# Gate and up of 18 of 22 feature chunks as seven block products instead of eight

**Profiler page.** How to read it: one execution, slowest core, us unless ns; L and a number is a source line. 1 busy time by engine, 2 the same in 40 slices (tenths; PEclk the granted TensorE clock), 3 DMA queues, 4 the chain that set the end, 5 groups by cost and what they waited for, 6 DMA issues and landing times.

```text
span 1336.9 us, 24040 instructions
## 1 busy us (share of the span) xinstructions
PE 1295.0 (97%) x9474; PEld 1244.8 (93%) x9474; DVE 749.0 (56%) x1152; ACT 507.5 (38%) x892; POOL 146.2 (11%) x154
## 2 busy tenths in 40 slices
PE   7987989999999999999999999999999999999998
PEld 6876668999999999999999988999899999999998
DVE  5888765745553355556654343588555543555522
ACT  7333453253332234333434434732433422334311
POOL 3970002500000000003200000034000000000000
PEclk9998999999999999999999999999999999999999
DMA  6547111442333223333222221223332322322332
GB/s 180 122 65 142 33 38 32 121 120 79 94 99 101 69 81 91 94 103 87 49 80 50 64 61 55 66 81 95 111 88 84 112 87 69 94 87 85 111 94 68
DMA packets 231688, 115.06 MB, mean 86 GB/s; under 512 B 34564, under 2 KB 228568, under 8 KB 231592
## 3 DMA queue, kind: packets, MB, share of 16 engines
q1 hardware_dynamic: 229208, 113.46, 30.8%
q10 hardware_dynamic: 2416, 0.70, 0.4%
HBM read 107.77 MB, written 7.38 MB: 86 GB/s over the span
## 4 chain that ended last, share of the span: by engine, by line
PE 81%; DVE 7%; ACT 4%; issue 3%; DMA 2%; POOL 1%; SPq 1%; ACTq 0%; DVEq 0%; POOLq 0%
PE ps L1921 23%; PE ps L1924 17%; PE ps L1922 11%; PE ps L2465 11%; PE ps L316 5%; PE ps L785 4%; PE ps L1060 1%; DVE wlo L645 1%; DMA s_u<-u_scratch 1%; DMA wraw<-in_w_gate 1%; PE ps L2741 1%; PE ps L2628 1%; PE ps L2603 1%; ACT at_p L1312 0%; PE ps L978 0%
## 5 line engine op out<-in xcount | busy, mean ns | idle before, releaser
L1921 PE MATMUL ps<-xx,whi 128*128 128x364 f32 x1408 | 349.1, 328 | 3.5 <-DVE wlo L275 3.5
L1924 PE MATMUL ps<-xx,wlo 128*128 128x272 f32 x1408 | 287.7, 285 | 0.0
L1924 PEld LDWEIGHTS ps<-xx,wlo 128*128 128x128 f32 x1408 | 248.8, 188 | 0.0
L1922 PE MATMUL ps<-xx,whi 128*128 128x360 f32 x704 | 230.7, 328 | 0.0
L1921 PEld LDWEIGHTS ps<-xx,whi 128*128 128x128 f32 x1408 | 217.4, 188 | 4.3 <-issue 2.2
L2122 DVE TENSOR_TENSOR low<-ps,low 128x544 f32<-128x544 f32 x88 | 63.8, 725 | 216.0 <-ACT low L2159 216.0
L275 DVE TENSOR_TENSOR wlo<-wraw,whi 128x1024 fp32r<-128x1024 f32 (+1 forms) x118 | 164.4, 1393 | 13.1 <-ACT whi L270 12.7
L2158 ACT COPY low<-ps 128x184 f32<-128x184 f32 x112 | 35.1, 313 | 347.3 <-PE ps L1924 347.3
L270 ACT CAST whi<-wraw 128x1024 fp32r<-128x1024 f32 (+1 forms) x118 | 135.4, 1148 | 39.4 <-PE ps L316 32.1
L1922 PEld LDWEIGHTS ps<-xx,whi 128*128 128x128 f32 x704 | 132.1, 188 | 0.0
L1921 PE MATMUL ps<-hx,whi 128*128 128x364 f32 x528 | 130.3, 327 | 0.0
(11 more groups left out here) (568 smaller groups left out, 2189.5 us busy)
## 6 DMA issues: line engine op xcount, KB each, us to landing
wraw<-in_w_gate SPq DMA_DIRECT2D x88, 256.0 KB, 3.0
wraw<-in_w_up SPq DMA_DIRECT2D x88, 256.0 KB, 3.1
wraw<-in_w_down SPq DMA_DIRECT2D x32, 384.0 KB, 3.7
wraw<-in_w_in_odd SPq DMA_DIRECT2D x48, 256.0 KB, 3.1
wraw<-in_w_down SPq DMA_DIRECT2D x32, 320.0 KB, 3.1
wraw<-in_w_in_even SPq DMA_DIRECT2D x20, 256.0 KB, 4.3
wraw<-in_w_out_odd SPq DMA_DIRECT2D x16, 256.0 KB, 3.0
ev_xs<-in_x_prompt SPq DMA_DIRECT2D x4, 512.0 KB, 6.6
```

What stands on the lines that cost most here:

```text
L1921: pe.matmul(K.ps[:, 2 * s + h, 0:WIDE], K.whi[s][:, k, :], a[:, k, h * WIDE:(h + 1) * WIDE], start=first, stop=False)
L1922: pe.matmul(K.ps[:, 4 + s, 0:2 * T - 2 * WIDE], K.whi[s][:, k, :], a[:, k, 2 * WIDE:2 * T], start=first, stop=last)
L1924: ins = pe.matmul(K.ps[:, 2 * s + h, 0:HT], K.wlo[s][:, k, :], a[:, k, h * WIDE:h * WIDE + HT], start=False, stop=last)
```

**Timings so far.**

- median of 3 runs: 1340.29 us
- span of the profiled execution: 1336.9 us
- PE busy: 1295.0 us (97%)
- DVE busy: 749.0 us (56%)
- ACT busy: 507.5 us (38%)
- POOL busy: 146.2 us (11%)
- share of the chain that ended last: PE, DVE, ACT: 81%, 7%, 4%
- mean DMA rate: 86 GB/s
- granted TensorE clock in 40 slices: nine tenths or more in all but the fourth slice, there 0.8

**Computes.**

```python
D_MODEL = 1024
D_FF = -(-8 * D_MODEL // (3 * 256)) * 256      # 2816

def swiglu(h, wg, wu, wd):
    return (jax.nn.silu(h @ wg) * (h @ wu)) @ wd

yp = yp + swiglu(rmsnorm(yp, norm_ffn[layer]), w_gate[layer], w_up[layer], w_down[layer])
ys = ys + swiglu(rmsnorm(ys, norm_ffn[layer]), w_gate[layer], w_up[layer], w_down[layer])
```

**Modification.** Four feature chunks of each layer stay ordinary panels (now plain, six matmuls a row chunk). For each of the other 18, a "unit", the up and gate weights of 1024 x 128 each and x are seen as two by two blocks: weights by up or gate and by row half (512 rows), x by row half and token half. The eight block products become seven, of sums and differences of blocks (Winograd's form). Six of them are split into high and low parts, 4 row chunks x 3 matmuls of 272 columns each; the seventh (number 2) is 4 plain f32 matmuls. Some sums are taken by accumulating in PSUM; ScalarE copies partial results out (a1, v, p5, u3) and VectorE adds them. x is normalised once on VectorE beforehand, and its sums are split once per layer. The weight sums and their splits are made for every unit. Down goes in three groups, of 8, 8 and 6 feature chunks. Only the last group of layer 1 is plain. The loads of mixer 1's constants and states move from the end of mixer 0 to the end of feed forward 0, because the buffers overlap. In all, 36 units over the two layers.

```diff
         sp.wait_ge(S["slo"], 4)
-        odd_loads(K, sp)
...
-            split_wide_hi(K, act, 1, c)
+            split_x_hi(K, act, 1, [c])
...
-            split_wide_lo(K, dve, 1, c)
+            split_x_lo(K, dve, 1, [c])
...
+PLAIN = 4
+UNITS = FC - PLAIN
+HALF = DC // 2
+SEGMENTS = ((0, 8), (8, 16), (16, 22))
+ORDER_OF_PRODUCTS = (1, 2, 6, 5, 7, 3, 4)
+FFN_PANELS = 2 * PLAIN + len(SEGMENTS) * DC
...
+        def load_unit(u):
+            if u == 1:
+                panel_ended(sp, 2 * PLAIN - 1)
+            if u >= 2:
+                product_ended(sp, u - 2, 2)
+                low_ready(sp, u - 2, 22)
+            for n, (w, h) in enumerate(((1, 0), (1, 1), (0, 0), (0, 1))):
+                sp.dma_start(block_of(B.raw[u % 2], n), v_in[w][u + PLAIN][:, h * HALF:(h + 1) * HALF, :]).then_inc(S[f"raw{u % 2}"], 16)
+        for q in range(2, 6):
+            load(q)
+        load_unit(0)
+        load(6)
+        load(7)
+        load_unit(1)
+        for n, (a, b) in enumerate(SEGMENTS):
+            u0, u1 = max(a, PLAIN) - PLAIN, b - PLAIN
+            for u in range(u0 + 2, u1):
+                load_unit(u)
+            q0 = 2 * PLAIN + DC * n
+            product_ended(sp, u1 - 1, 1)
+            load(q0)
+            load(q0 + 1)
+            if b < FC:
+                load_unit(u1)
+            for q in range(q0 + 2, q0 + DC):
+                load(q)
+            if b < FC:
+                load_unit(u1 + 1)
         if layer == 0:
+            product_ended(sp, UNITS - 1, 4)
+            odd_loads(K, sp)
             dmas = odd_panel_dmas(K)
             load_panels(K, sp, g_next, lambda s, i: dmas(2 * i + s), 0, 1)
             return
...
+        def three(out, hi, lo, xh, xl, first, last, onto=False):
+            pe.matmul(out, hi, xh, start=first, stop=False, skip_group_check=onto)
+            pe.matmul(out, hi, xl, start=False, stop=False, skip_group_check=onto)
+            return pe.matmul(out, lo, xh, start=False, stop=last, skip_group_check=onto)
+        def plain_panel(q):
+            s = slot(q)
+            pe.wait_ge(K.lo_ready[s], turn(q) + 1)
+            pe.wait_ge(K.acc_free[s], turn(q))
+            for k in range(DC):
+                if q == 0:
+                    pe.wait_ge(sem("x_lo"), DC * norm + k + 1)
+                if q == 1 and k == 2:
+                    if layer:
+                        pe.wait_ge(sem("ml_c_new"), 4)
+                    rms_pe(K, pe, norm)
+                for h in range(2):
+                    t = slice(h * HT, (h + 1) * HT)
+                    ins = three(ps[:, 2 * s + h, 0:HT], K.whi[s][:, k, :], K.wlo[s][:, k, :], K.xh[:, k, t], K.xl[:, k, t],
+                                k == 0, k == DC - 1)
+            ins.then_inc(K.panel_done[s], 1)
...
+        def product(u, j, out, hi, lo, first=False):
+            if u == 0:
+                x_split(pe, j)
+            for k in range(HALF):
+                ins = three(out, hi[:, k, :], lo[:, k, :], B.xh[j][:, k, :], B.xl[j][:, k, :], first and k == 0,
+                            k == HALF - 1, not first)
+            return ins
+        def unit(u):
+            b0, b1, b2 = banks(u)
+            par, s = u % 2, slots[u % 2]
+            low_ready(pe, u, 11)
+            if early(u):
+                taken(pe, last_panels(u))
             else:
-                multiply_wide(K, pe, g_down[half], hx, before)
+                pe.wait_ge(S["silu"], 2 * done(u - 2))
+            product(u, 1, b0, B.h11, B.l11, first=True).then_inc(S["product"], 1)
+            if not early(u):
+                combined(pe, u - 2, "c11")
+            raw_wait(pe, u)
+            if u == 0:
+                x_summed(pe, 4)
+            for k in range(HALF):
+                ins = pe.matmul(b1, block_of(B.raw[par], 1)[:, k, :], B.xb[:, 2, k, :], start=k == 0, stop=k == HALF - 1)
+            ins.then_inc(S["product"], 1)
+            low_ready(pe, u, 24)
+            copied(pe, u, "a1")
+            product(u, 6, b0, B.h24[par][:, 0], B.l24[par][:, 0]).then_inc(S["product"], 1)
+            low_ready(pe, u, 31)
+            if not early(u):
+                combined(pe, u - 2, "c12")
+            product(u, 5, b2, B.h31[s][:, 1], B.l31[s][:, 1], first=True).then_inc(S["product"], 1)
+            copied(pe, u, "v")
+            product(u, 7, b0, B.h31[s][:, 0], B.l31[s][:, 0]).then_inc(S["product"], 1)
+            copied(pe, u, "p5")
+            product(u, 3, b2, B.h24[par][:, 1], B.l24[par][:, 1]).then_inc(S["product"], 1)
+            low_ready(pe, u, 22)
+            copied(pe, u, "u3")
+            product(u, 4, b0, B.h22, B.l22).then_inc(S["product"], 1)
+        for q in range(2 * PLAIN):
+            plain_panel(q)
+        for n, (a, b) in enumerate(SEGMENTS):
+            for u in range(max(a, PLAIN) - PLAIN, b - PLAIN):
+                unit(u)
+            for q in range(2 * PLAIN + DC * n, 2 * PLAIN + DC * (n + 1)):
+                down_panel(q)
+                m = q - (FFN_PANELS - DC)
+                if layer and m >= 5:
+                    for u in range(4 * (m - 5), 4 * (m - 4)):
+                        transpose_unit(pe, u)
...
+        def normed_x(m):
+            if m == 0:
+                dve.wait_ge(sem("rms_ready"), norm)
+                if layer:
+                    dve.wait_ge(sem("ml_out_c"), 256)
+            dve.scalar_tensor_tensor(B.xb[:, 2 * (m // HALF):2 * (m // HALF) + 2, m % HALF, :], halves(K.resid[:, m, :]),
+                                     K.gains[:, norm, m:m + 1], halves(K.rstd[:]), ALU.mult, ALU.mult).then_inc(S["x_sides"], 1)
+        def sum_x(j):
+            b11, b12, b21, b22 = (B.xb[:, n] for n in range(4))
+            if j == 5:
+                x_normed(dve)
+                dve.tensor_tensor(B.t[5][:], b11, b12, ALU.subtract).then_inc(S["x_sides"], 1)
+            elif j == 7:
+                dve.tensor_tensor(B.t[7][:], b22, b12, ALU.subtract).then_inc(S["x_sides"], 1)
+            elif j == 6:
+                x_summed(dve, 7)
+                dve.scalar_tensor_tensor(B.t[6][:], B.t[5][:], -1.0, b22, ALU.mult, ALU.subtract).then_inc(S["x_sides"], 1)
+            else:
+                x_summed(dve, 6)
+                dve.scalar_tensor_tensor(B.t[4], B.t[6][:], -1.0, b21, ALU.mult, ALU.subtract).then_inc(S["x_sides"], 1)
+        def low_x(j):
+            x = {1: B.xb[:, 0], 3: B.xb[:, 3], 4: B.t[4]}.get(j)
+            x_summed(dve, 4)
+            dve.wait_ge(S["xh"], len(XH) * layer + XH.index(j) + 1)
+            dve.tensor_tensor(B.xl[j][:], B.t[j][:] if x is None else x, B.xh[j][:].bitcast(F32), ALU.subtract).then_inc(S["x_sides"], 1)
+        def sums31(u):
+            raw_wait(dve, u)
+            if unit0 + u:
+                low_ready(dve, u - 1, 31)
+            raw = B.raw[u % 2]
+            dve.tensor_tensor(B.s31[:], raw[:, 0:4:3, :], raw[:, 2:3, :].broadcast_to([P, 2, HALF * P]), ALU.add).then_inc(S["sums"], 1)
+        def sum2(u):
+            summed(dve, u, 31)
+            if unit0 + u:
+                low_ready(dve, u - 1, 24)
+            dve.tensor_tensor(B.s24[:, 0, :], B.s31[:, 1, :], B.raw[u % 2][:, 0, :], ALU.add).then_inc(S["sums"], 1)
+        def sum4(u):
+            summed(dve, u, 2)
+            dve.tensor_tensor(B.s24[:, 1, :], B.s24[:, 0, :], B.raw[u % 2][:, 1, :], ALU.add).then_inc(S["sums"], 1)
...
+        def c11(u):
+            product_ended(dve, u, 2)
+            dve.wait_ge(hid_lo, chunk0 + PLAIN + u)
+            copied(dve, u, "a1")
+            dve.tensor_tensor(up[:, 0:HT], banks(u)[1], B.a1[:], ALU.add).then_inc(S["combined"], 1)
+        def c12(u):
+            product_ended(dve, u, 3)
+            copied(dve, u, "v")
+            dve.tensor_tensor(up[:, HT:T], banks(u)[2], B.v[:], ALU.add).then_inc(S["combined"], 1)
+        def c22(u):
+            copied(dve, u, "u3")
+            copied(dve, u, "p5")
+            if u:
+                dve.wait_ge(S["silu"], 2 * done(u - 1))
+            dve.tensor_tensor(gate[:, 0:HT], B.u3[:], B.p5[:], ALU.add).then_inc(S["combined"], 1)
...
+            for u in range(u0, u1):
+                more = u + 1 < u1
+                if more:
+                    sums31(u + 1)
+                if u > u0:
+                    hidden(u - 1)
+                low22(u)
+                if more:
+                    sum2(u + 1)
+                if u > u0:
+                    hidden_low(PLAIN + u - 1)
+                c11(u)
+                if more:
+                    sum4(u + 1)
+                    low31(u + 1)
+                    low11(u + 1)
+                    low24(u + 1)
+                else:
+                    split_lo_of(dve, q0)
+                c22(u)
+                c12(u)
+            hidden(u1 - 1)
+            hidden_low(b - 1)
+            split_lo_of(dve, q0 + 1)
...
+            for u in range(u0, u1):
+                more = u + 1 < u1
+                if u > u0:
+                    silu_lower(u - 1)
+                high22(u)
```

(261 more changed lines are left out.)

331 lines of the change are left out of this document (195 added, 136 removed).

**Effect.** New time over old: 0.9891, so faster.

| | median | range | ratio to the kernel before, in the same job |
|---|---|---|---|
| changed kernel, 5 runs | 1327.18 us | 1322.04 to 1335.05 | 0.9891 [0.9854, 0.9928] |
| kernel before beside it, 5 runs | 1341.44 us | 1340.24 to 1344.86 without one outlier | |
| changed kernel again, another chip, 5 runs | 1323.65 us | 1321.44 to 1332.45 | 0.9843 [0.9820, 0.9867] |
| kernel before beside that, 9 runs | 1343.09 us | 1340.56 to 1347.33 | |

The outlier, 4448 us, is an execution of the kernel before; it counts in the median of the five, which is 1340.87 us without it. The change makes the kernel faster by 1.1% in the first job and 1.6% in the second. The profiled execution of the changed kernel has a span of 1319.7 us, against 1336.9 us before.

A forecast was written before the change was run, and what follows sets the result against it. TensorE was taken to bound the feed forward, with VectorE the near limit. From 1340.3 us, 28.5 us of gain less 9 us of waits gave 1321 us, between 1308 and 1342 us 8 times in 10; faster 0.83.

The forecast's parts named there:

- The forecast total: Whole kernel: 1340.3 us less 28.5 us of gain plus 9 us of new waits gives 1321 us.
- the ordinary chunks: Feed forward: these become plain, 0.75 for 0.738 us a row chunk, and cost about 2 us.
- The price of a unit: Feed forward on TensorE: 72 fp32r matmuls take 9.0 us and four f32 matmuls 1.9 us, 11.0 us a unit.
- the saving: Feed forward: a unit takes 0.8 us less than the 11.8 us feature chunk; 36 units give back 30 us.
- the near limit: VectorE in a unit: sums and low parts 6.6 us, combinations and hidden chunk 2.9 us, 9.5 of 11.0 us.
- TensorE would keep its pace: Units: each partial result ScalarE copies has one other product, 1.5 us or more, to hide under.
- The waits: New waits at changes between down and units and at mixer 1's loads, taken as 9 us in all.
- each joint of units and down: Down and units change over five times a layer instead of three, about 1 us each.
- mixer 1's loads: Start of mixer 1: its loads queue ahead of its first weight panels, some 3 us.
- The strongest way to slower: VectorE's queue, with its waits, sets the unit at 12.3 us, ending at about 1368 us; slower overall had 0.13.

**Why the prediction was right, and where its terms were off.**

**The main cause.** The kernel is faster by 1.1% to 1.6% (1341.4 to 1327.2 us in one job, 1343.1 to 1323.7 us in another) because TensorE sets the feed forward and has less to do there. Seven block products take it 10.90 us a unit (gate and up of one feature chunk), where the wide panels took 11.84 us a feature chunk; 36 units give back 33.8 us. With one block product computed twice, and nothing else changed, a unit took 12.42 us and the kernel 1373.3 us, 2.1% slower than the kernel before: the whole gain hangs on the eighth product. About half of the 33.8 us is lost again, most of it in waits at the joints and at the lower clock behind them: the profiled executions differ by 17.2 us.

**The forecast total owes something to luck.** It was 28.5 us of gain less 9 us of waits, 19.5 us, for a time of 1321 us; the medians differ by 14.3 us in one job and by 19.4 us in the other. By an estimate from the profiles the gain was 32.3 us: 33.8 less 2.2 for the ordinary chunks, which now take six narrow matmuls a row chunk (0.757 us) for five wide ones (0.740 us), plus 0.7 where layer 1's down became wide. With 17.2 us left, 15.1 us net were lost. Both terms were too small, by 4 and by 6 us, and these misses partly cancel.

**The price of a unit was right, and a little high.** It was put together from 72 fp32r matmuls at the pace of the old plain panels (0.125 us) and four f32 matmuls at mixer 0's (0.485 us), 11.0 us in all. Measured 10.90. Twelve added matmuls cost 12.42 - 10.90 = 1.52 us, 0.126 us each, so the 72 take 9.1 us and the four f32 products the other 1.8 us, 0.45 us each (what is left over, not timed by itself), or 3.6 times an fp32r product of the same 272 columns. The Trainium skill, in "FP8 and Floating Point Precision" (TensorE Precision Notes), says that true FP32 takes "4 passes through PE array"; by that rule four of 0.126 us would be 0.50 us, and the trace lies a tenth below. An f32 product is thus dearer than the three-product split (0.38 us), but it needs no split on VectorE. Together with 11.84 for 11.8 us of a chunk before, the saving is 0.94 us a unit instead of the 0.8 forecast, 34 us instead of 30. (The forecast's own unrounded figures give 0.87 us and 31 us.)

**VectorE was named the near limit; it is near, and it holds nobody up in the steady units.** The forecast had it at 9.5 of 11.0 us, from mean durations of single operations: 6.6 us for the sums and low parts and 2.9 us for the rest. (At its own rate the 5120 elements of sums and low parts make 6.3 us.) The recorded durations of a full unit do add up to 9.5 us, but VectorE is busy for 8.8 us. Operations that follow one another overlap in the records: one that starts at 318.87 us and lasts 0.68 us has its successor at 319.47. A sum of means overstates this queue by 0.7 us. The 8.2 us that the eight steady units show in the mean are lower still because the last unit of a group prepares no weights (4.65 us). That TensorE would keep its pace was right: it is busy in 87.22 of 87.22 us.

**The waits were forecast in the wrong places and too small.** The forecast was 1 us at each joint of units and down, and 3 us for mixer 1's loads, 9 us in all. (The 9 does not follow from these: ten joints and the loads make 13 us, the four joints that are new and the loads 7 us.)
- The joints between units and down cost nothing that shows: eight down panels of 8 row chunks take 47.36 us with TensorE busy throughout.
- The first unit of each layer, which the sum had no term for, cost 4.1 and 5.5 us. VectorE splits the six x operands of the block products and the weights of unit 0 at once, begins the sums of unit 1 late, and ScalarE, in order, holds back the copies of partial results that TensorE needs to free its banks. With ScalarE's first two copies moved ahead the waits of 0.83 and 2.60 us became one of 3.81 us, because ScalarE's next split waited 2.87 us for a VectorE that was still splitting x; with three, one of 2.59 us. What is late is VectorE, and only before the first units of a layer.
- The loads of mixer 1's states (2.1 MB) ahead of its first weight panels cost TensorE 5.5 us standing, plus about 3 us at the lower clock just after, not 3 us. With the states issued behind the weights, that stretch went from 42.8 to 37.9 us and the wait from 5.5 to 0.55 us. The Trainium skill, "DMA: Bandwidth & Descriptors" (Queues, rings and completion order), says that each DMA engine consumes a queue's descriptors in order; the trace agrees, as the states' 2 KB packets moved until 643.3 us and those of the weights, issued from 635.0 us on, only behind them; the first of these issues took 5.57 us, and 0.58 us when the weights were issued first.
- The last down panels of layer 0, with 6 row chunks, lose another 1.8 us: 42.83 us less the wait of 5.47 are 37.4, where 240 matmuls at 0.148 us are 35.5. Three waits of about 0.24 us are in it; the rest is 1.1 us in which TensorE is recorded as busy, and its cause is open.

**What the forecast didn't have: the clock.** Executions of the changed kernel spread by 11 to 13 us, and the longer ones are those with the lower mean clock. Two profiled executions of the same kernel differ by 10.4 us; the lower of the two clock levels (half of the full one) stands for 27.3 us in one and 56.2 us in the other. A part of these stretches lies right behind the new waits: TensorE stood for 5.5 us before 648.5 us, and the clock is low from 647.7 to 654.6 us; it stood for 2.6 us before 989.0 us, and the clock is low from 989.1 to 992.5. But the same wait of 2.6 us before 320.9 us brought none in the first profile (in the second one it did, for 3.4 us), and others lie in mixer 1, which the change leaves alone. That the new waits make the changed kernel's runs spread more than the old one's was not shown: with the longest of them all but gone, one execution still had 39.1 us at the lower level. The profiled execution of the kernel before had 25.1 us, so the clock hardly bears on the 17.2 us between the two profiles. The kernel before spread by 7 us in its later jobs too.

**The strongest way to slower** was VectorE's queue setting the unit at 12.3 us. It did not happen, by the trace (TensorE waits for nothing in the steady units) and by the doubled product: eight units grew from 87.22 to 99.33 us by the added TensorE work alone, with the same 66 us of work on VectorE.

**What to carry to other kernels.**

Here TensorE was busy all of the time, and a block scheme of seven products for eight paid although its sums fall on VectorE: these took 8.8 of 10.9 us of a unit, and each partial result had another product to hide under. Price such a scheme per unit by the pace of like matmuls in the same trace, here within 1%. Then look for the price at the ends: the first unit, where all of the preparation falls together, and loads that must move because buffers now overlap. Put what TensorE needs next ahead of what is merely large in the same queue.

**What the runs showed of the hardware.**

- An f32 product of 272 columns costs 0.45 us of TensorE in a row of four (0.485 us in mixer 0), an fp32r one 0.126 us; five wide matmuls of 1632 columns in all take 0.740 us (130.24 us for 176 such sets), six of 272 columns 0.757 us at this pace.
- The lower clock level costs 0.36 us of span for each us that it lasts in this kernel (10.4 us for 28.9 us more of it). It is not in every execution: the same kernel has it for 10.2 us from 690.3 us in one, with TensorE busy throughout since 652.5 us, and not at all there in another. But it comes back at the same places of mixer 1: the four profiles of variants with moved loads or copies have it between 682 and 706 us, and three of them between 845 and 854 us too.
- VectorE's records of successive operations overlap by some 0.08 us (62 pairs in eight units), so that means add up to more than the queue takes: 9.5 us for the 8.8 us of a full unit.
